# The final RMSNorm moved into the last part of the FFN's down projection, tile by tile

### What does this kernel compute?

```python
    h = rms_norm(x, norm2_w[layer]) * (1.0 + sc2) + sh2
    gate, up = jnp.split(h @ w_gate_up[layer], 2, axis=-1)
    x = x + g2 * ((jax.nn.silu(gate) * up) @ w_down[layer])
return rms_norm(x, final_norm_w)      # x * rsqrt(mean(x*x) + EPS) * w, float32
```

### What does the change do?

In the last part alone the four `wd` groups are loaded and scaled first, one after the other, and then the loops are exchanged: the row tile is outside, the column group inside. After a tile's four column groups, `final_tile` norms that tile and stores it. The `fnw` vector, the two output buffers and the scratch of the squares lie in `h2T`, which nothing reads after the last gate and up products. The barrier between the two stages and the separate norm loop go; the operations themselves and their shapes stay as they were.

```diff
--- before.py
+++ after.py
@@ -869,6 +869,15 @@
                     tiles = [(lambda t=t: (xres[:, t, :], R_x[t])) for t in range(8)]
                     rms_norm_T(ph_n, tiles, a2, sh2, h2T, R_h2, "_n2")
                     fw.barrier()
+                def final_tile(tt, fnw, junk, ssq, ob, obR, R_f, R_sq, R_jf):
+                    fw.op(A, lambda: nc.scalar.activation(junk[:], xres[:, tt, :], AF.Square, accum_out=ssq[:, tt:tt + 1]), reads=R_x[tt], writes=[R_jf, R_sq])
+                    fw.op(V, lambda: nc.vector.tensor_scalar(ssq[:, tt:tt + 1], ssq[:, tt:tt + 1], 1.0 / D, EPS, op0=ALU.mult, op1=ALU.add), reads=[R_sq], writes=[R_sq])
+                    fw.op(A, lambda: nc.scalar.sqrt(ssq[:, tt:tt + 1], ssq[:, tt:tt + 1]), reads=[R_sq], writes=[R_sq])
+                    fw.op(V, lambda: nc.vector.reciprocal(ssq[:, tt:tt + 1], ssq[:, tt:tt + 1]), reads=[R_sq], writes=[R_sq])
+                    s_ = tt % 2
+                    fw.op(V, lambda: nc.vector.scalar_tensor_tensor(ob[s_][:], xres[:, tt, :], ssq[:, tt:tt + 1], fnw[:], op0=ALU.mult, op1=ALU.mult),
+                          reads=R_x[tt] + [R_sq, R_f], writes=[obR[s_], R_h2])
+                    fw.dma(SP, out_d[tt * 128:(tt + 1) * 128, :], ob[s_][:], reads=[obR[s_]], is_out=True)
                 NPART = 11; FPP = 4
                 actL = [sb(ph, f"act{i}", [128, FPP, NT], BF16) for i in range(2)]; R_actL = [fw.R(f"act{i}") for i in range(2)]
                 wgu = [sb(ph, f"wgu{i}", [128, 16, 128], BF16) for i in range(4)]; wguR = [fw.R(f"wgu{i}") for i in range(4)]
@@ -894,13 +903,18 @@
                             fw.op(A, lambda pg=pg, s_=s_: nc.scalar.activation(sgb[s_][:], pg[:], AF.Silu), reads=[pgR], writes=[sgbR[s_]])
                             fw.op(V, lambda pu=pu, fi=fi, g=g, s_=s_: nc.vector.tensor_tensor(
                                 act[:, fi, g * 512:(g + 1) * 512], pu[:], sgb[s_][:], op=ALU.mult), reads=[puR, sgbR[s_]], writes=[R_act])
+                    last = (part == NPART - 1)
+                    slots = []
                     for cg in range(4):
                         s2 = wdc[0] % 4; wdc[0] += 1
+                        slots.append(s2)
                         fw.dma(P, wd[s2][:], w_dn[part * FPP * 128:(part + 1) * FPP * 128, cg * 512:(cg + 1) * 512].rearrange("(f p) c -> p f c", p=128),
                                writes=[wdR[s2]])
                         fw.op(V, lambda s2=s2, cg=cg: nc.vector.tensor_tensor(
                             wd[s2][:], wd[s2][:], g2bc[:, cg * 512:(cg + 1) * 512].unsqueeze(1).to_broadcast([128, FPP, 512]), op=ALU.mult),
                             reads=[R_mod, wdR[s2]], writes=[wdR[s2]])
+                        if last:
+                            continue
                         for tt in range(8):
                             pt, pr = fw.ps()
                             for fi in range(FPP):
@@ -910,11 +924,33 @@
                             fw.op(V, lambda pt=pt, tt=tt, cg=cg: nc.vector.tensor_tensor(
                                 xres[:, tt, cg * 512:(cg + 1) * 512], pt[:], xres[:, tt, cg * 512:(cg + 1) * 512], op=ALU.add),
                                 reads=[pr, R_xc[tt][cg]], writes=[R_xc[tt][cg]])
+                    if last:
+                        class _V:
+                            def __init__(self, v):
+                                self.v = v
+
+                            def __getitem__(self, k):
+                                return self.v
+                        h2v = lambda a, b_: h2T[:, a:b_, :].rearrange("p a b -> p (a b)")
+                        fnw = _V(h2v(0, 4).bitcast(F32)); ob = [_V(h2v(4, 8).bitcast(F32)), _V(h2v(8, 12).bitcast(F32))]
+                        junk = _V(h2v(12, 14)); ssq = sb(ph, "ssqf", [128, 8])
+                        R_f = fw.R("fnw"); R_sq = fw.R("ssqf"); R_jf = R_h2
+                        obR = [fw.R(f"ob{i}") for i in range(2)]
+                        fw.dma(SP, fnw[:], fnw_d[0:1, :].partition_broadcast(128), writes=[R_f, R_h2])
+                        for tt in range(8):
+                            for cg in range(4):
+                                s2 = slots[cg]
+                                pt, pr = fw.ps()
+                                for fi in range(FPP):
+                                    fw.op(T, lambda pt=pt, fi=fi, tt=tt, s2=s2: nc.tensor.matmul(
+                                        pt[:], act[:, fi, tt * 128:(tt + 1) * 128], wd[s2][:, fi, :], start=(fi == 0), stop=(fi == FPP - 1)),
+                                        reads=[R_act, wdR[s2]], writes=[pr])
+                                fw.op(V, lambda pt=pt, tt=tt, cg=cg: nc.vector.tensor_tensor(
+                                    xres[:, tt, cg * 512:(cg + 1) * 512], pt[:], xres[:, tt, cg * 512:(cg + 1) * 512], op=ALU.add),
+                                    reads=[pr, R_xc[tt][cg]], writes=[R_xc[tt][cg]])
+                            final_tile(tt, fnw, junk, ssq, ob, obR, R_f, R_sq, R_jf)
                 fw.barrier()
-            with contextlib.ExitStack() as ph:
-                fnw = sb(ph, "fnw_sb", [128, D]); junk = sb(ph, "junkf", [128, D], BF16); ssq = sb(ph, "ssqf", [128, 8]); R_f = fw.R("fnw"); R_sq = fw.R("ssqf"); R_jf = fw.R("junkf")
-                ob = [sb(ph, f"ob{i}", [128, D]) for i in range(2)]; obR = [fw.R(f"ob{i}") for i in range(2)]
-                fw.dma(SP, fnw[:], fnw_d[0:1, :].partition_broadcast(128), writes=[R_f])
+            if False:
                 for tt in range(8):
                     fw.op(A, lambda tt=tt: nc.scalar.activation(junk[:], xres[:, tt, :], AF.Square, accum_out=ssq[:, tt:tt + 1]), reads=R_x[tt], writes=[R_jf, R_sq])
                     fw.op(V, lambda tt=tt: nc.vector.tensor_scalar(ssq[:, tt:tt + 1], ssq[:, tt:tt + 1], 1.0 / D, EPS, op0=ALU.mult, op1=ALU.add), reads=[R_sq], writes=[R_sq])
```

### Where does the old version spend its time?

The page is one execution under the profiler, slowest core; times in us unless marked ns, Lnnn a source line. Parts: engine busy times, 40 slices in busy tenths (PEclk is TensorE's granted clock), DMA queues, the critical chain, the costliest instruction groups (busy, mean ns, idle before and its releaser), DMA issues.

```text
span 3286.7 us, 29730 instructions; the slowest of 8 cores (3255.1 to 3286.7 us)
## 1 busy us (share of the span) xinstructions
PE 2257.2 (69%) x10520; PEld 1061.7 (32%) x10520; DVE 1063.1 (32%) x1640; ACT 436.5 (13%) x740; POOL 406.2 (12%) x486
## 2 busy tenths in 40 slices
PE   3354476575757590578788377489888889888883
PEld 0021125252525240233333133233333334333331
DVE  0211121212121105766666232142234422344335
ACT  0132201111111210021111100400000000000002
POOL 1111121212121100112112000011110111100100
PEclk7555578786878695555555688699999999999996
DMA  7988851111111230000000820367735677445742
GB/s 129 206 170 177 170 104 26 26 26 26 26 26 26 20 32 18 0 1 1 1 1 1 179 43 9 34 69 77 75 36 53 68 77 77 49 45 61 77 52 115
DMA packets 287314, 198.01 MB, mean 60 GB/s; under 512 B 203584, under 2 KB 267584, under 8 KB 282176
## 3 DMA queue, kind: packets, MB, share of 16 engines
q0 software_dynamic: 277664, 151.04, 37.5%
q1 hardware_dynamic: 9504, 45.07, 4.0%
HBM read 338.73 MB, written 8.39 MB: 106 GB/s over the span
## 4 chain that ended last, share of the span: by engine, by line
PE 61%; DMA 14%; DVE 12%; ACT 5%; issue 4%; POOL 2%; DVEq 0%; ACTq 0%; POOLq 0%; SPq 0%
PE psum L890 19%; PE psum L907 11%; DMA sb_wada<-w_ada 7%; PE psum L739 7%; PE psum L366 5%; PE psum L400 4%; PE psum L854 4%; PE psum L521 3%; DVE sb_wd L901 3%; DMA sb_wv<-w_in 2%; PE psum_y L723 2%; PE psum L410 2%; PE psum_y L789 1%; DMA sb_wglu<-w_glu 1%; DVE sb_state L446 1%
## 5 line engine op out<-in xcount | busy, mean ns | idle before, releaser
L890 PE MATMUL psum<-sb_h2T,sb_wgu 128*128 128x512 bf16 x2816 | 611.1, 380 | 12.5 <-DMA sb_wgu<-w_gu 12.5
L907 PE MATMUL psum<-sb_wd,sb_act 128*128 128x512 bf16 x1408 | 370.4, 430 | 141.4 <-DVE sb_wd L901 141.4
L890 PEld LDWEIGHTS psum<-sb_h2T,sb_wgu 128*128 128x128 bf16 x2816 | 275.6, 98 | 346.1 <-issue 14.8
L910 DVE TENSOR_TENSOR sb_xres<-psum,sb_xres 128x512 f32<-128x512 f32 x352 | 243.3, 692 | 170.0 <-PE psum L907 170.0
L907 PEld LDWEIGHTS psum<-sb_wd,sb_act 128*128 128x128 bf16 x1408 | 148.8, 108 | 363.1 <-issue 241.4
L895 DVE TENSOR_TENSOR sb_act<-psum,sb_sgb 128x512 bf16<-128x512 f32 x88 | 60.9, 692 | 573.6 <-PE psum L890 573.6
L110 POOL DMA_DIRECT2D sb_wgu<-w_gu x88 | 100.6, 1144 | 1069.3 <-PE psum L890 908.4
L366 PE MATMUL psum<-sb_h1T,sb_wv 128*128 128x512 bf16 x768 | 175.8, 394 | 82.9 <-DMA sb_wv<-w_in 82.9
L739 PE MATMUL psum<-sb_uT,sb_h1T 32*128 32x256 bf16 (+1 forms) x512 | 220.4, 625 | 0.0
L894 ACT ACTIVATE sb_sgb<-psum 128x512 bf16<-128x512 f32 x88 | 52.5, 597 | 1012.5 <-PE psum L890 1012.5
L253 PE MATMUL psum<-sb_wada,sb_crep 128*128 128x512 bf16 x256 | 117.3, 582 | 86.9 <-DMA sb_wada<-w_ada 52.7
(11 more groups left out here) (213 smaller groups left out, 2126.5 us busy)
## 6 DMA issues: line engine op xcount, KB each, us to landing
sb_wada<-w_ada POOLq DMA_DIRECT2D x96, 512.0 KB, 10.4
sb_wgu<-w_gu POOLq DMA_DIRECT2D x88, 512.0 KB, 9.9
sb_wd<-w_dn POOLq DMA_DIRECT2D x44, 512.0 KB, 16.7
sb_wv<-w_in POOLq DMA_DIRECT2D x16, 1024.0 KB, 13.3
sb_xs<-xp SPq DMA_DIRECT2D x8, 1024.0 KB, 9.3
sb_xs<-xm SPq DMA_DIRECT2D x8, 1024.0 KB, 18.9
sb_xres<-xm SPq DMA_DIRECT2D x8, 1024.0 KB, 21.4
sb_wo<-w_out POOLq DMA_DIRECT2D x4, 2048.0 KB, 33.9
```

The source lines that it names most:

```text
L890: fw.op(T, lambda w=w, pt=pt, kc=kc, g=g: nc.tensor.matmul(pt[:], w[:, kc, :], h2T[:, kc, g * 512:(g + 1) * 512], start=(kc == 0), stop=(k ...
L907: fw.op(T, lambda pt=pt, fi=fi, tt=tt, s2=s2: nc.tensor.matmul(pt[:], act[:, fi, tt * 128:(tt + 1) * 128], wd[s2][:, fi, :], start=(fi == ...
L910: fw.op(V, lambda pt=pt, tt=tt, cg=cg: nc.vector.tensor_tensor(xres[:, tt, cg * 512:(cg + 1) * 512], pt[:], xres[:, tt, cg * 512:(cg + 1) ...
```

### What were the times without the change?

| stretch of the slowest core, us from the span's start | length | what runs there |
|---|---|---|
| whole span | 3286.7 | TensorE busy 69%, VectorE 32%, ScalarE 13% |
| 3189.8 to 3237.0, down projection of the last part | 47.2 | TensorE busy 34.33, VectorE 31.01; granted clock 0.86; DMA share 0.00 |
| 3237.0 to 3286.7, final norm and stores | 49.7 | VectorE busy 21.36, ScalarE 18.92, TensorE 0; DMA share 0.46 |

### What did the forecast say?

VectorE was to bound the joined end at 8.2 us a tile: from 3189.8 us, scalings to 3198.9, first norm to 3208.3, seven tiles to 3265.8, store to 3269.7. It predicted 3278 us, range 3269 to 3288.

### Did it help?

The edit saved 0.81% of the run time.

The changed kernel took 0.9919 of the time before, with a 95% interval of [0.99, 0.9938] (medians 3275.45 and 3299.65 us). A second set of runs of the same kernel, taken later, gave 0.9959 [0.9935, 0.9984] (3268.8 and 3280.75 us; the medians include disturbed runs, the ratios leave them out). So it is faster by 0.4 to 0.8%, inside 2%.

A forecast was written before the change was run, and what follows sets the result against it.

The forecast's parts named there:

- the norm's 49.7 us: Final norm behind the last down projection, TensorE idle: at most 49.7 us of this second stage could be hidden.
- most of the norm could not be hidden: Norm chain: VectorE, in order, also empties PSUM; 5.43 us norm plus four adds of 0.69 us make 8.2 us a tile.
- the sum: End of the kernel: from 3189.8 us, scalings, first norm, seven tiles and last store reach 3269.7 against 3286.7, gaining 17 us.
- Four scalings: Start of the last down projection: four weight scalings of 2.28 us end at 3198.9 us.
- The first scale of the norm: First tile: fourth group's matmuls and add end at 3201.6 us; norm with table load, 5.43 + 1.28 us, at 3208.3.
- A tile: Joined products and norm: 8.2 us each, bound by VectorE; seven tiles end at 3265.8 us.
- The last store: End of the kernel, after the last tile: the store adds 3.9 us, giving 3269.7 us.
- the 4.8 us load of the norm's weights: Load of fnw for the final norm: 4.8 us exposed before, now hidden under the scalings and counted in the sum.
- The way to slower: Joined stretch: TensorE doesn't run ahead, 13 us a tile in series, about 3311 us; slower by over 2%: 0.01.
- The forecast's 6.9 us of matmuls a tile: Last down projection: TensorE needs 16 x 0.43 = 6.9 us a tile, six banks ahead, so hides behind VectorE.

### Why was the prediction right, and where its reason was not?

The forecast was 3278 us, a gain of 17 us, and within 2%. From the first scaling of the last part to the end of the span, the stretch that the change touches, the slowest core took 78.3 us in place of 96.9, a gain of 18.6 us. Two sets of runs gave ratios of 0.9919 and 0.9959, so time, direction and size hold. That the first median, 3275.45 us, lies within 3 us of the forecast is in part luck: the two ratios stand for gains of about 27 and 13 us.

**The main cause** of the gain is a part of the change that the forecast counted without setting it apart: the last part's four weight scalings now stand ahead of its products. Moving those scalings alone, with loops, barrier and separate norm as before, cut the stretch from the first scaling to the end from 96.9 to 82.8 us on the slowest core, 14.1 of the 18.6 us. Three waits of TensorE for a scaling, 3.14 us each, went, and the products, which ran partly at the lower clock behind those waits, took 29.68 us in place of 34.33. Before, each of those scalings stood in VectorE's queue behind the adds of the group before, so that TensorE ran dry three times.

**The overlap brought 4.7 us.** With the same kernel but all norms behind all products the stretch was 83.0 us against 78.3. The forecast opened with the norm's 49.7 us as what could be hidden, while three quarters of the gain came out of the stage ahead of it. It then said, rightly, that most of the norm could not be hidden, because VectorE does both jobs in order. That part of its argument was shown: the tile's own chain stayed serial, the adds were laid into it, and a tile went from 5.43 to 7.94 us. With the norms behind the products, the products ran on for 24 us after the first tile's adds (from 11.4 to 35.5 us after the first scaling). That time is saved, but seven tiles are 7 x 2.5 = 17.5 us longer, and the first tile's square no longer runs under the products (2.4 us). That leaves 4.3 us, close to the 4.7 measured. When each norm was issued one tile later, so that the next adds fill the wait for the square, a tile took 5.54 us and the stretch 62.9 us; VectorE's wait for the square fell from 17.7 to 2.2 us.

The Trainium skill states VectorE's queue in "TensorE: Matmul & The Clock Gate", section "Architectural detail: the array is 16× 32×32, not 1× 128×128": "ACT/DVE are strict FIFO". The trace agrees, with that 17.7 us in eight waits, in seven of which products of the next tile lay ready in PSUM.

**The terms of the sum.** Four scalings took 8.89 us (forecast 9.1). The first scale of the norm ended 18.25 us after the start (forecast 18.5). A tile took 7.94 us (forecast 8.2, since four adds in a row take 2.48 us and not 4 x 0.69). The last store needed 4.5 us behind the last scale (forecast 3.9). Together that is 78.3 us against 79.9.

**One statement was wrong without moving the sum:** that the 4.8 us load of the norm's weights was exposed before. The chain of waits does run through it, but the square, the table load and the small steps took nearly as long beside it; VectorE's first scale in the kernel before waited only 0.74 us for it:

```profile
3242.15 2.35 DVE L924 SCALAR_TENSOR_TENSOR sb_ob<-sb_xres,sb_ssqf,sb_fnw_sb 128x2048 f32<-128x2048 f32 x1 [0.74 <-DMA sb_fnw_sb<-fnw]
```

Loading it early, exchanging the loops and dropping the barrier together left the stretch where it was, at 83.0 us against 82.8 with the scalings alone: the norm followed sooner on the last add, and the last add came 2.5 us later.

**The way to slower**, products and norm in series at 13 us a tile, did not come: TensorE ran ahead in its six banks and had its 16 matmuls done in 3.6 to 6.0 us of each 7.94 us. The forecast's 6.9 us of matmuls a tile multiplied the mean duration of one, 0.43 us, by 16, but matmuls overlap: in the changed kernel 128 of them kept TensorE busy for 38.7 us, 4.8 a tile. The sum did not use it.

**What stays open.** The first set of runs shows a gain of about 27 us (20 to 33 by its interval), more than the 14 to 19 us of the stretch; the second shows 0.0041 x 3280.75 = 13 us (5 to 21). The stretch of the changed kernel was 78.1 to 78.5 us in the one trace of each set, so the difference most likely lies in the stages ahead of it, whose length differs by some 30 us between the cores of one execution; no run settles that. Nor was it tried to make the norm itself shorter. In the kernel before, ScalarE's square of each later tile waited for VectorE's scale of the tile before, 21.0 us in seven waits, because all tiles share one buffer and one dependency for the sums of squares. What the norm would take with a buffer for each tile, no run shows.

### What carries over to other kernels?

When a serial chain is laid under a product loop, write down the order of the engine that serves both: the gain is the work that fills its waits, and issuing the chain one tile later gave three times as much here (15.4 us) as the overlap itself (4.7 us). When a change reorders several things at once, price each alone; here the small scalings that feed the matmul groups belonged ahead of the adds (14.1 us), a part that the change carried along with its loops. A load on the chain of waits is worth only the time by which it comes later than the next thing that would have held the engine.

### What did the runs show of the hardware that was not expected?

The same wait of 3.14 us did not cost the same on all cores. Before, after such a gap, the second and third product groups of cores 0 to 3 ran at a mean granted clock of 0.70 and 0.82 (9.96 and 8.55 us for 32 matmuls: part at 1.2, part at 2.4 GHz), while those of cores 4 to 7 ran at 1.00, all at 2.4 GHz, in 7.07 us. So the last part was 4.4 us longer on one die than on the other, with the same program and the same waits. It is not the die as such. In the sixth of the 11 parts of the same trace cores 0 to 3 too ran their second to fourth groups in 7.07 us each behind gaps of 3.14 us; and in the four traces taken after the first two, all eight cores took 47.1 us for the untouched parts ahead of the last, which is the slower pattern. The Trainium skill describes waits between matmul groups that put the array back on its lower clock ("TensorE: Matmul & The Clock Gate", section "HAM oscillation — how this bites in real kernels"). The trace agrees for the last part on cores 0 to 3 and shows that the same gap can also pass without it. What decides between the two, no run here shows. In the changed kernel the stretch is the same on both dies to 0.4 us although TensorE's matmuls ran at a mean clock of 0.79 to 0.82, because VectorE sets the pace.
